# One extra piece of expert weights held ahead of the ring, in space that the attention stages have left

## The edit

A ninth place is made for one piece, the third one of expert 1 (piece 8 in the order of use: rows 512 to 767 of `w_gu`). Its two row blocks lie apart: one in `kv_all`, behind the bias rows, over the old key/value rows and keys; one in the last 2048 columns of `const`, where the constants that only attention uses have been moved together. It is used once, in this role only. The parameters of the first layer norm (`ln1`) move from `kv` to the same columns of `const`. The two loads of the extra piece are issued once the first layer norm is done, between the loads of the biases and that of piece 7. All later pieces move up by one place in the ring of eight: piece 9 waits for the first used piece, as piece 8 did. To give the first four experts other buffers than the rest, TensorE's program has group 0 of four experts written out ahead of the loop, and one loop over the remaining groups in place of two nested ones. The waits for the stores of the old rows are counted by a constant, `N_STORED = 13`.

```diff
--- before.py
+++ after.py
@@ -125,7 +125,8 @@
     parts["sin_T"] = sin[:, d].T * np.where(i % DH < half, -1.0, 1.0)[:, None]
     partner = i // DH * DH + (i % DH + half) % DH
     parts["swap"] = (i[:, None] == partner[None, :])
-    last = [f"level{lv}" for lv in LEVELS[1:]] + ["cos_row", "sin_row", "cos_T", "sin_T", "swap"]
+    last = ["causal", "cmp_mask", "cmp_any", "new_mask", "win_mask", "heads1", "heads2", "carry", "own_batch",
+            "block_no", "same_group"] + [f"level{lv}" for lv in LEVELS[1:]] + ["cos_row", "sin_row", "cos_T", "sin_T", "swap"]
     names = [k for k in parts if k not in last] + last
     return {k: np.asarray(parts[k], np.float32) for k in names}
 
@@ -168,6 +169,7 @@
 
 KEY_BANK = [4, 5, 7]
 NSLOT, PIECES = 8, 6
+N_STORED = 13
 
 
 class OwnSteps:
@@ -266,8 +268,10 @@
         ckT = part(const, rope_at + 3 * GD, [DB, NCS])
         hT = xTv
 
-        kv = sb("kv", [P, 3, KVW])
-        kT = sb("kT", [P, 2, NT])
+        kv_all = sb("kv_all", [P, DF + 2 * DF])
+        kv = part(kv_all, 0, [3, KVW])
+        kT = part(kv_all, 3 * KVW, [2, NT])
+        extra_gu = [part(kv_all, DF, [2 * DF]), part(const, CONST_N - 2 * DF, [2 * DF])]
         gates = sb("gates", [P, 16 * NT])
         gatesT = part(gates, 0, [16, NT])
         pair_rows = part(gates, 0, [2, 2, GD])
@@ -293,7 +297,7 @@
         hi_flat, hg_flat = (t[:, :, :].rearrange("p t n -> p (t n)") for t in (hi, hg))
         kt_stage = ([part(work, at, [512]) for at in (3712, 4224, 5760, 6272)]
                     + [part(hi_flat, 512 * n, [512]) for n in range(3)] + [part(hg_flat, 0, [512])])
-        ln1 = part(kv[:, :, :].rearrange("p t n -> p (t n)"), 0, [2, D])
+        ln1 = part(const, CONST_N - 2 * D, [2, D])
 
         h_rows = part(work, 0, [3, D])
         y_rows = part(work, 3 * D, [3, D])
@@ -355,7 +359,7 @@
         ye = part(gates, 3456, [512])
         pick_rows = part(gates, 3968, [3, CAP])
         pg = part(gates, 4160, [3, 2, CAP])
-        bias = part(kv[:, :, :].rearrange("p t n -> p (t n)"), 0, [DF])
+        bias = part(kv_all, 0, [DF])
 
 
         x_loaded, const_loaded = sem("x_loaded"), sem("const_loaded")
@@ -397,6 +401,7 @@
         ex_ready, select_ready, place_done, place_ready = sem("ex_ready"), sem("select_ready"), sem("place_done"), sem("place_ready")
         y_started = sem("y_started")
         piece_free = sem("piece_free")
+        extra_loaded = pairs_loaded
         piece_loaded = [sem(f"piece_loaded{k}") for k in range(NSLOT)]
         sel_ready = sem("sel_ready")
         pick_ready, pick_shifted, pg_ready = sem("pick_ready"), sem("pick_shifted"), sem("pg_ready")
@@ -633,16 +638,22 @@
             for n in range(2):
                 sp.dma_start(bias[32 + 32 * n:64 + 32 * n, :], ins["b_gu"][0, :, n * DF:(n + 1) * DF]).then_inc(params_loaded, 16)
             sp.dma_start(bias[96:128, :], ins["b_dn"][0]).then_inc(params_loaded, 16)
+            sp.wait_ge(stored, 16 * N_STORED)
+            for a in range(2):
+                sp.dma_start(extra_gu[a], ins["w_gu"][0, 1, 4 * P:6 * P, :].rearrange("(p a) n -> p a n", p=P)[:, a, :]).then_inc(extra_loaded, 16)
             sp.wait_ge(logits_done, 3)
             load_piece(7, 1, 1)
 
             def load_group(group, expert_at, last=False):
 
-                for n in range(NSLOT, 4 * PIECES if last else 4 * PIECES + NSLOT):
+                for n in range(2 * NSLOT + 1, 4 * PIECES if last else 4 * PIECES + 2 * NSLOT + 1):
                     e, j = n // PIECES, n % PIECES
                     sp.wait_ge(piece_free, group * (4 * PIECES) + (n - NSLOT + 1 + PIECES))
-                    load_piece(n % NSLOT, expert_at(e), j)
-
+                    load_piece((n - 1) % NSLOT, expert_at(e), j)
+
+            for n in range(NSLOT + 1, 2 * NSLOT + 1):
+                sp.wait_ge(piece_free, n - NSLOT + PIECES)
+                load_piece((n - 1) % NSLOT, n // PIECES, n % PIECES)
             sp.wait_ge(place_ready, 2)
             more = sp.value_load(rounds_i[0:1, 1:2], min_val=0, max_val=4)
             with sp.If(more > 0):
@@ -654,7 +665,7 @@
                 load_group(more * (NE // 4) + e4, lambda n: e4 * 4 + n)
             group = more * (NE // 4) + (NE // 4 - 1)
             load_group(group, lambda n: NE - 4 + n, last=True)
-            sp.wait_ge(piece_free, group * (4 * PIECES) + (2 * NSLOT + 1 + PIECES))
+            sp.wait_ge(piece_free, group * (4 * PIECES) + (2 * NSLOT + 2 + PIECES))
             for n, name in enumerate(("ln2_g", "ln2_b")):
                 sp.dma_start(ln2[n], ins[name].partition_broadcast(P).rearrange("p a n -> p (a n)")).then_inc(params_loaded, 16)
 
@@ -1279,9 +1290,17 @@
                 def piece(j):
 
                     n = PIECES * q + j
-                    slot = n % NSLOT
-                    pe.wait_ge(piece_loaded[slot], group * 48 + (16 * (n // NSLOT + 1) + (16 if slot < 4 else 0)))
+                    if group is 0 and n == NSLOT:
+                        pe.wait_ge(extra_loaded, 16 + 32)
+                        return NSLOT
+                    at = n if group is 0 and n < NSLOT else n - 1
+                    slot = at % NSLOT
+                    pe.wait_ge(piece_loaded[slot], group * 48 + (16 * (at // NSLOT + 1) + (16 if slot < 4 else 0)))
                     return slot
+
+                def weights_gu(slot, a, c0):
+
+                    return extra_gu[a][:, c0:c0 + 512] if slot == NSLOT else ring_gu[slot][:, a, c0:c0 + 512]
 
                 pe.wait_ge(xe_copied, i + 1)
                 pe.wait_ge(u_ready, i + 1)
@@ -1292,7 +1311,7 @@
                         for half in range(2):
                             c0 = n * DF + half * 512
                             last = pe.matmul(psum[2 + n][half * CAP:(half + 1) * CAP, :], xe[:, k % 4, (k // 4) * CAP:(k // 4 + 1) * CAP],
-                                             ring_gu[slot][:, k % 2, c0:c0 + 512], start=(k == 0), stop=False, skip_group_check=True)
+                                             weights_gu(slot, k % 2, c0), start=(k == 0), stop=False, skip_group_check=True)
                     if k % 2:
                         last.then_inc(piece_free, 1)
                 pe.wait_ge(sel_ready, i + 1)
@@ -1344,10 +1363,11 @@
             keep_busy(1)
             pe.wait_ge(params_loaded, 80)
             rounds = rounds_of(pe)
-            with pe.Fori(0, rounds) as r:
-                with pe.Fori(0, NE // 4) as e4:
-                    for q in range(4):
-                        expert(r * (NE // 4) + e4, q)
+            for q in range(4):
+                expert(0, q)
+            with pe.Fori(1, rounds * (NE // 4)) as group:
+                for q in range(4):
+                    expert(group, q)
             last_one = rounds * NE
             pe.wait_ge(ye_copied, last_one + 1)
             pe.wait_ge(pgT_copied, last_one + 1)
@@ -1712,7 +1732,7 @@
                 with pool.Fori(0, NE) as e:
                     expert(e, r * NE + e)
 
-            pool.wait_ge(stored, 16 * n_stored)
+            pool.wait_ge(stored, 16 * N_STORED)
             pool.wait_ge(cmp_rows_stored, 16)
             pool.wait_ge(states_stored, 16 * DB)
             pool.wait_ge(state_p_stored, 16)
```

## What the kernel has to compute

```python
logits = (xt @ w_router + b_router)
top_v, top_e = lax.top_k(logits, TOP_K)          # 4 of 32
gate = jax.nn.softmax(top_v, axis=-1)
...
def expert_block(args):
    xb, e = args
    h = xb @ w_gu[e] + b_gu[e]
    gt = jnp.minimum(h[:, :D_FF], SWIGLU_LIMIT)
    up = jnp.clip(h[:, D_FF:], -SWIGLU_LIMIT, SWIGLU_LIMIT)
    return ((up + 1.0) * (gt * jax.nn.sigmoid(SWIGLU_ALPHA * gt))) @ w_dn[e] + b_dn[e]
...
y = LN2(alpha * h + sum over the experts of gate * expert(h))
```

## The kernel as it stood

| | |
|---|---|
| time, median of 3 | 1411.1 us (1410.31 to 1413.05) |
| the profiled execution's own time | 1411.72 us |
| its span | 1410.0 us |
| TensorE busy | 1375.9 us, 98% |
| VectorE / ScalarE / GpSimd busy | 31% / 21% / 7% |
| experts' `w_gu` products (L1294) begin at | 471.06 us |
| last `w_dn` products (L1327) begin at | 1382.30 us |
| read from HBM in the whole span | 471.54 MB |

### One profiled run, no edit

How to read it: one execution, slowest core, us unless ns; L and a number is a source line. 1 busy time by engine, 2 the same in 40 slices (tenths; PEclk the granted TensorE clock), 3 DMA queues, 4 the chain that set the end, 5 groups by cost and what they waited for, 6 DMA issues and landing times.

```text
span 1410.0 us, 20556 instructions
## 1 busy us (share of the span) xinstructions
PE 1375.9 (98%) x7829; PEld 656.1 (47%) x7829; DVE 440.2 (31%) x946; ACT 296.8 (21%) x507; POOL 93.6 (7%) x122
## 2 busy tenths in 40 slices
PE   9999999999999999999999999999999999999996
PEld 6667999766775433333333333333333333333332
DVE  0355774763335311131112211221122111221115
ACT  1125531342211311121112111111111111111111
POOL 0031400203000000000000000000000000000000
PEclk9999999999999999999999999999999999999998
DMA  8831340729785899999999999999999999999992
GB/s 293 287 104 57 109 165 25 209 80 294 210 336 207 338 413 428 427 429 428 429 427 429 429 428 429 428 428 429 428 429 429 428 429 428 429 429 428 429 428 112
DMA packets 77473, 476.62 MB, mean 338 GB/s; under 512 B 9490, under 2 KB 37458, under 8 KB 52658
## 3 DMA queue, kind: packets, MB, share of 16 engines
q1 hardware_dynamic: 73184, 464.85, 81.2%
q0 software_dynamic: 2288, 9.51, 2.0%
q10 hardware_dynamic: 1954, 1.63, 0.4%
HBM read 471.54 MB, written 8.59 MB: 341 GB/s over the span
## 4 chain that ended last, share of the span: by engine, by line
PE 82%; DMA 15%; DVE 2%; ACT 1%; issue 0%; SPq 0%
PE bank L1294 24%; DMA big<-in_w_gu 14%; PE bank L1327 13%; PE bank L992 4%; PE bank L1266 4%; PE bank L1245 4%; PE bank L754 3%; PE bank L738 2%; PE bank L1161 2%; PE bank L809 2%; PE bank L811 2%; PE bank L817 2%; PE bank L1174 2%; PE bank L1238 2%; PE bank L1256 1%; PE bank L1316 1%
## 5 line engine op out<-in xcount | busy, mean ns | idle before, releaser
L1294 PE MATMUL bank<-big,gates 128*64 128x512 f32 x1536 | 338.0, 594 | 5.8 <-DMA big<-in_w_gu 5.3
L1294 PEld LDWEIGHTS bank<-big,gates 128*64 128x64 f32 x1536 | 107.9, 137 | 217.6 <-issue 203.0
L1327 PE MATMUL bank<-big,gates 128*64 128x512 f32 x768 | 170.1, 595 | 0.0
L2377 DVE TENSOR_SCALAR gates<-bank 128x512 f32<-128x512 f32 x32 | 22.1, 692 | 437.1 <-PE bank L1307 437.1
L1633 ACT ACTIVATE gates<-gates 128x512 f32<-128x512 f32 x32 | 20.1, 630 | 454.8 <-DVE gates L2377 454.8
L1327 PEld LDWEIGHTS bank<-big,gates 128*64 128x64 f32 x768 | 53.0, 137 | 114.1 <-issue 114.1
L1707 POOL TENSOR_TENSOR gates<-gates,nsaT 128x192 f32<-128x192 f32 x64 | 31.4, 513 | 982.6 <-PE bank L1337 863.1
L2400 DVE TENSOR_TENSOR work<-work,bank 128x512 f32<-128x512 f32 x128 | 82.0, 682 | 42.6 <-PE bank L1266 42.6
L2396 DVE TENSOR_TENSOR work<-work,bank 128x256 f32<-128x256 f32 x32 | 13.5, 421 | 202.2 <-PE bank L1269 202.2
L1266 PE MATMUL bank<-gates 64*128 64x512 f32 x260 | 73.4, 641 | 0.9 <-ACT gates L1643 0.9
L1641 ACT ACTIVATE gates<-bank 128x512 f32<-128x512 f32 x32 | 19.1, 597 | 258.4 <-PE bank L1269 258.4
(11 more groups left out here) (387 smaller groups left out, 1620.1 us busy)
## 6 DMA issues: line engine op xcount, KB each, us to landing
big<-in_w_gu SPq DMA_DIRECT2D x96, 2048.0 KB, 25.0
big<-in_w_dn SPq DMA_DIRECT2D x48, 2048.0 KB, 28.3
front_rows<-in_w_gu SPq DMA_DIRECT2D x16, 2048.0 KB, 24.3
front_cols<-in_w_gu SPq DMA_DIRECT2D x16, 2048.0 KB, 25.7
front_rows<-in_w_dn SPq DMA_DIRECT2D x8, 2048.0 KB, 29.5
front_cols<-in_w_dn SPq DMA_DIRECT2D x8, 2048.0 KB, 31.0
big<-in_w_in SPq DMA_DIRECT2D x5, 2048.0 KB, 8.4
big<-in_cache_cmp_kv SPq DMA_DIRECT2D x64, 128.0 KB, 2.6
```

What stands on the lines that cost most here:

```text
L1294: last = pe.matmul(psum[2 + n][half * CAP:(half + 1) * CAP, :], xe[:, k % 4, (k // 4) * CAP:(k // 4 + 1) * CAP], ring_gu[slot][:, k % 2, c ...
L1327: last = pe.matmul(psum[5][half * CAP:(half + 1) * CAP, :], act_T[:, k % 4, (k // 4) * CAP:(k // 4 + 1) * CAP], ring_dn[slot][:, k % 4, ha ...
```

## Forecast, written ahead of the run

The prediction took the transfers to bound the late expert stage, at 4.89 us a piece. One piece fewer in the saturated stream, with tail and TensorE work unchanged, gave 1411.1 - 4.9 = 1406.2 us, range 1403.8 to 1409.2 us.

## Measured

Run time stayed within half a per cent, down by 0.15%.

The changed kernel takes 1409.47 us (median of 20 runs, 1407.05 to 1412.88), the kernel before 1411.41 us beside it (20 runs, 1408.88 to 1416.78). The ratio is 0.9985, 95% interval 0.9978 to 0.9992: 1.9 us less, where 4.9 us were forecast.

What follows compares the result with a forecast made beforehand.

Steps and rivals of the forecast that it cites:

- The transfers set the end: Late expert stage: transfers pace it at 29.37 us an expert against TensorE's 28.42, so 9.8 us of the end are theirs.
- There is an idle stretch for the extra load ahead of the experts: DMA slices from 436 to 476 us: 7 us with room for a transfer of 4.9 us.
- The first recycled buffer comes free when it did: Start of the recycled loads: unchanged, with one piece fewer to bring, so everything the transfers pace ends 4.9 us earlier.
- The program's new form costs nothing: TensorE's program: the written-out first group of four experts adds no TensorE work.
- The way to the other side: Expert stage: fetching the second program copy stalls TensorE some 9 us, ending about 1415 us; slower by over 0.2%: 0.04.
- the debt: Start of expert 31's down product: 1382.30 us against 1372.5 at TensorE's own pace, 9.8 us owed to the transfers.

## Review

### Why the prediction was wrong

The prediction had the direction and missed the size: it said 4.9 us less, and 1.9 us came.

- *The transfers set the end, 9.8 us of it are owed to them, and a piece is worth 4.9 us.* This held. With the load of a piece in the middle of the stream (expert 14) cut away, the changed kernel's expert stage (from its first `w_gu` product to its last `w_dn` products) fell from 908.8 to 904.6 us, 4.2 us of the 4.9, and its time from 1409.5 to 1405.9 us.
- *There is an idle stretch for the extra load ahead of the experts.* This held: the hole of 123 GB/s in an 8 us slice is filled. Piece 7, behind the extra load, is full 6.6 to 7.6 us into the expert stage and no longer at 0.2 us, which is early enough for TensorE; but the first load into a freed buffer queues behind it and is full at 11.5 us in one run and at 12.5 us in another, against 11.5 us before.
- *The first recycled buffer comes free when it did, so everything that the transfers pace ends 4.9 us earlier.* This is the step that failed. It took the stream of loads as saturated from the first one into a freed buffer. At that point TensorE frees buffers as fast as the transfers fill them; they only fall behind by 29.37 - 28.42 = 0.95 us an expert. The extra place allows one more load ahead just until its piece, the third of expert 1, is used; then the changed kernel has the same loads allowed as the one before. From 42.6 to 52.6 us into the stage no buffer comes free. When expert 2 frees its first one, the kernel before still has 1.3 MB on the way, about 3 us; the changed kernel, with one piece fewer to bring, has nothing, and its transfers stand still for 3.8 us (107 GB/s in the slice from 524 to 528 us, before 414).
- **The main cause of the measured outcome**: about half of the lead, the 4.9 us by which one piece less puts the transfers ahead, is lost in that gap, before the stretch in which a lead counts. Both kernels issue the next load, of piece 18 (the first of expert 3), 52.6 us into the stage; it has landed at 62.6 us before and at 60.2 us in the changed kernel (60.3 us in a second run), so 2.3 us of the 4.9 are left. The last piece that TensorE waits for lands 2.5 (1.9) us earlier in the stage than before, and the stage is 2.5 (1.9) us shorter. That a further lead is worth nothing there was shown directly: with one more early piece cut away, the fourth of expert 1, piece 18 landed at 60.3 us and the stage took 908.9 us against 908.8.
- *The program's new form costs nothing.* This held: in the kernel before, with the first four experts written out and nothing else, the time was 1411.3 us against 1411.45 us beside it.
- *The way to the other side: TensorE stands still for some 9 us while the second copy of its program is fetched, which ends at 1415 us.* This didn't happen: TensorE's own pace stayed at 28.41 us an expert from expert 1 to expert 19 (28.42 before), and no run shows a stall of 9 us. The sum was off too: 9 us less the 4.9 us that the debt still absorbs is 4.1 us above the forecast of 1406.2 us, so 1410.3 us and not 1415. What the traces show of the fetch is small and lies with the transfers: the stage holds ten packets of 16 KB of instructions and not five, and each sets one of a load's 16 increments back, by some 1.4 us in sum.

The gap is not the whole account, though. With a piece of expert 13 in the extra place the gap was gone, but the stage was only 3.8 us shorter than before, 1.3 to 1.9 us shorter than the changed kernel's, and the time, 1408.65 against 1408.81 us, no different. With the place filled five times in a row the time was 1406.9 us and the stage 3.5 us shorter than before. A load is only of use when all of it has landed. The Trainium skill, "DMA: Bandwidth & Descriptors", section "Why a DMA increments its semaphore by 16 and not by 1", says that a transfer runs on up to 16 engines that finish independently, and that only the full count means that all data have landed. The traces agree: the 16 increments of the last awaited load come over 3.5 us in the kernel before, over 2.1 and 2.6 us in two runs of the changed one, over 4.4 us with the piece of expert 13 and over 5.0 us with the five fills. The gap costs the mean increment 3.7 us, but the last one 2.9 us, as all of them start together again behind it; without the gap the last one keeps its lag, and fetched instructions add to it. With the piece of expert 13 the sum closes: of 4.9 us, 0.7 are lost as the first load into a freed buffer lands later (12.2 against 11.5 us), 0.4 as the last increment falls behind by that much more than before on the way, and 3.8 are left. That its median time shows nothing of this stays open: each stage is that of a single execution.

### What to carry to other kernels

An extra buffer that is filled once buys a lead only for as long as its piece is unused. If the transfers don't trail when it is given up, they catch up with the ring's limit and stand still, and the lead is gone. So look at the stretch where the buffer is given up, not only at the one where the waits stand: compare what has been issued with what has been moved at the moment the next buffer comes free, and see when the load issued then has landed.

In a stage that starts at compute's pace and ends at the transfers', a byte saved once the transfers trail counts nearly in full (4.2 us of 4.9 here, at expert 14). One saved before that counts only as far as the transfers don't run dry: the first piece taken out brought 2.5 and 1.9 us, a second one at expert 1 nothing.

### What the hardware showed beyond that

Ahead of the experts TensorE waits for the window cache, and in some executions the clock falls to its lower level (1.2 GHz) at that wait or within 3 us behind it. In nine profiled executions TensorE stood still there for 1.5 to 2.1 us. The clock fell in four of them, after 1.92, 1.95, 2.12 and 2.13 us, and stayed at full in five, after 1.53 to 1.78 us and, in the second run of the changed kernel, after 2.04 us; the length of the wait alone doesn't tell the two apart. Eight products take 1.06 us at the full clock and 1.94 us at the lower. The products behind the wait, with the idle time ahead of them in brackets, first before:

```profile
329.25 1.06 PE L1096 MATMUL bank<-const,big 128*128 128x128 f32 x8 [1.78 <-DMA big<-in_cache_win_kv]
```

then after:

```profile
329.64 1.94 PE L1107 MATMUL bank<-const,big 128*128 128x128 f32 x8 [2.13 <-DMA big<-in_cache_win_kv]
```

The merge's products then begin at 390.94 us and not at 387.85, 3.1 us later, of which the later end of the wait is 0.4 us and the clock the rest: more than the change brought. A comparison of two single executions would have shown no gain at all.
